# A fused two-block layer stack on one Trainium2 core: layer boundaries computed in token halves

## The chip, the cores and the metric

One core of a Trainium2 chip runs the whole program in one launch. The metric is the device time of an execution in microseconds. Three runs of the kernel before give a median of 3641.07 us, the lowest 3639.11 us, the highest 3645.52 us. Everything that is said of its inside comes from one profiled execution.

## The reference

512 tokens of width 2048 (float32) pass four layers: two of a first kind ("block 0" here), two of a second ("block 1"). Cut to what matters:

```
h = rms_norm(x, g_pre)                  # block 1 also: * (1 + scale) + shift, from silu(c) @ w_mod
proj = h @ w_in                         # 2048 x 5952 (block 0), 2048 x 5648 (block 1)
y = token mixers of proj, gated         # attentions; block 1: window attention, spatial gating, gated linear attention
out = y @ w_out                         # 2048 x 2048
x = x + gain * rms_norm(out, g_post)
```

A layer's norms are over the 2048 columns of each token. So no token's x is known before its whole row of out is there, and no product with the next w_in can use a token before its x is normalised. Different tokens don't depend on each other here.

## The kernel before

**Tiles and panels.** The 512 tokens are four tiles of 128 (t = 0 to 3). A weight matrix is worked through in panels of 512 columns: 12 of w_in and 4 of w_out in a layer of block 0 (NP = 16; panel 1 has only 320 columns), 11 and 4 in block 1 (NP2 = 15). The contraction of 2048 is 16 steps k of 128, taken in 8 pairs j (ND = 8). For a pair, one DMA of 512 KB brings two 128 x 512 weight tiles into one of two buffers of `stage` (RS = 2); ScalarE copies them to `whi` in the format fp32r (L1136), and VectorE writes the remainder stage - whi to `wlo` (L1497). `whi` and `wlo` are rings of four pairs (RH = 4). TensorE then computes, for each k and each token tile, three products into that tile's PSUM bank `LIN[t]` (L714 to L716): x_hi w_lo, x_hi w_hi, x_lo w_hi. A panel is 16 x 4 x 3 = 192 matmuls, and a pair j serves 24 of them. The activations `act_hi` and `act_lo` are made from x (or from the mixed Y) by transposes on TensorE (L733), a copy on ScalarE (L1230, or L1238 for block 1), and a subtraction on VectorE (L1603, or L1614).

**What orders the work.** Every engine runs its own program, written out in order, and semaphores join them. The queue of SyncE issues the weight DMAs: `double` (L561 to L568) waits until `wlo` of the pair two back is written, since that frees the stage buffer. ScalarE and VectorE each walk the same pairs in `panel`: six pairs of their panel, the first two of the next one (LEAD = 2), and then they take the finished banks out of PSUM, for which they wait for TensorE. The side work of the mixers is hung on numbered steps s = 16 p + k (`side1`, `side`).

**A layer's end and start.** `out_panel` squares each bank with a running sum (L1315) and multiplies it by the gain into Y (L1666). After the last panel `residual` (L1669) adds up the sums, finds 1/sqrt in 13 small instructions (`rsqrt`), waits for the old x, which was loaded from HBM into `xs`, and writes the new x into Y (L1675, one instruction a tile). `square_sums` (L1215) stores each tile to HBM and squares it (L1222), `normalise` (L1589) writes x times its 1/sqrt (L1595, eight instructions of 1024 columns), and the first `turns` of panel 0 can run. At the start of the program the same steps follow the loads of c, x and the norm gains. Before the first panel of w_out, the transposes of Y wait in the same manner.

**Others.** GpSimd computes silu(c) @ w_mod through layers 1 and 2 (L2308 to L2328), with a DMA of 256 KB for each of 384 steps. `mod_row_out` on ScalarE stores each finished row of 512 sums to HBM with elements of 4 bytes (L1212), 12 times in each of the two layers of block 0.

## Time and profile before

| | us |
|---|---|
| median of 3 runs (lowest, highest) | 3641.07 (3639.11, 3645.52) |
| profiled execution, its time | 3639.24 |
| its span, first to last instruction | 3637.6 |
| TensorE matmuls busy | 3469.6 (95%) |
| VectorE, ScalarE, GpSimd busy | 1711.3, 1127.8, 1149.0 |
| bytes moved by DMA | 430.92 MB, 118 GB/s on the mean |

The page gives busy time by engine and by group of instructions; "idle before" of a group is the time that its engine stood still just before its instructions, with the releaser that ended it. TensorE is busy nearly all the time, so what counts is where it isn't, and what feeds it.

### The profile page before, as it was taken

The numbers are of one execution on the slowest core, as the hardware profiler recorded it, in microseconds if no ns is written. First come the engines' busy times: TensorE is split into PE (matmuls) and PEld (weight loads), VectorE is DVE, ScalarE is ACT, GpSimd is POOL, SyncE is SP. The second block draws the span as 40 slices with busy tenths as digits, with TensorE's granted clock in tenths as the row PEclk, the third lists the DMA queues.
The fourth block names the chain that finished last, engine by engine and source line by source line (L and its number), as shares of the span: only waits on it lengthen the run. The fifth ranks groups of instructions, "written<-read, shape, count | busy, mean of one in ns | idle before, by whom it ended". The sixth has DMA issues, their size and how long they took to land.

```text
span 3637.6 us, 52700 instructions
## 1 busy us (share of the span) xinstructions
PE 3469.6 (95%) x17181; PEld 2808.8 (77%) x17181; DVE 1711.3 (47%) x2904; ACT 1127.8 (31%) x1918; POOL 1149.0 (32%) x1244
## 2 busy tenths in 40 slices
PE   6999999999799999899997999999997999999998
PEld 5867878878586688788786878877886878877786
DVE  4633376443445235754425335545535435645533
ACT  3122323332221333333323235322323225432221
POOL 5664565664176556666600000012000000002000
PEclk9999999999899999999998999999998999999999
DMA  7544554455364355445633322322433322322342
GB/s 250 139 112 135 122 146 114 131 169 157 113 196 125 99 140 140 124 127 133 210 95 114 99 64 63 94 68 67 165 104 107 99 70 65 96 70 59 121 140 98
DMA packets 197406, 430.92 MB, mean 118 GB/s; under 512 B 33918, under 2 KB 38969, under 8 KB 191016
## 3 DMA queue, kind: packets, MB, share of 16 engines
q1 hardware_dynamic: 146344, 292.60, 27.4%
q0 software_dynamic: 33536, 109.10, 11.2%
q10 hardware_dynamic: 17280, 26.07, 2.0%
q8 instruction: 139, 2.28, 0.3%
q14 instruction: 107, 0.88, 0.1%
HBM read 406.61 MB, written 24.75 MB: 119 GB/s over the span
## 4 chain that ended last, share of the span: by engine, by line
PE 85%; DVE 6%; issue 4%; DMA 3%; ACT 2%; DVEq 0%; ACTq 0%; POOL 0%; SPq 0%; POOLq 0%
PE bank L714 21%; PE bank L716 20%; PE bank L715 20%; PE bank L787 4%; PE bank L807 3%; DMA stage<-in_w_in 2%; PE bank L773 2%; PE bank L796 2%; PE bank L709 1%; PE bank L733 1%; PE bank L711 1%; PE bank L710 1%; PE bank L919 1%; PE bank L1051 1%; PE bank L898 1%
## 5 line engine op out<-in xcount | busy, mean ns | idle before, releaser
L714 PE MATMUL bank<-wlo,act_hi 128*128 128x512 f32 (+1 forms) x3712 | 1498.9, 404 | 16.7 <-DVE wlo L1497 10.1
L716 PE MATMUL bank<-whi,act_lo 128*128 128x512 f32 (+1 forms) x3712 | 1444.2, 389 | 0.0
L715 PE MATMUL bank<-whi,act_hi 128*128 128x512 f32 (+1 forms) x3712 | 1441.9, 388 | 0.0
L1497 DVE TENSOR_TENSOR wlo<-stage,whi 128x1024 fp32r<-128x1024 f32 (+1 forms) x496 | 673.9, 1363 | 725.6 <-ACT whi L1136 723.0
L714 PEld LDWEIGHTS bank<-wlo,act_hi 128*128 128x128 f32 x3712 | 700.8, 189 | 192.8 <-issue 27.2
L716 PEld LDWEIGHTS bank<-whi,act_lo 128*128 128x128 f32 x3712 | 699.9, 189 | 148.0
L715 PEld LDWEIGHTS bank<-whi,act_hi 128*128 128x128 f32 x3712 | 701.5, 189 | 137.3 <-issue 7.7
L1136 ACT ACTIVATE whi<-stage 128x1024 fp32r<-128x1024 f32 (+1 forms) x496 | 513.9, 1044 | 743.4 <-DMA stage<-in_w_in 318.3
L2328 POOL TENSOR_TENSOR macc<-macc,mprod 128x512 f32<-128x512 f32 x360 | 508.5, 1412 | 66.5 <-POOL mprod L2321 66.5
L2321 POOL TENSOR_SCALAR mprod<-wmod,csil 128x512 f32<-128x512 f32 x384 | 307.0, 799 | 342.4 <-DMA wmod<-in_w_mod 280.6
L2366 POOL DMA_DIRECT2D macc<-in_gla_w_gate_up x4 | 2.1, 527 | 1079.3 <-DVE Y L1985 1079.3
L2308 POOL DMA_DIRECT2D wmod<-in_w_mod x384 | 223.0, 581 | 340.6 <-POOL macc L2328 158.9
L2384 POOL TENSOR_TENSOR zone<-zone 128x512 f32<-128x512 f32 x48 | 67.8, 1412 | 390.7 <-DVE zone L2150 390.7
L1261 ACT ACTIVATE zone<-bank 128x512 f32<-128x512 f32 x128 | 76.6, 598 | 235.5 <-PE bank L796 235.5
L733 PE MATMUL bank<-ident,zone 128*128 128x128 f32 x256 | 44.2, 314 | 83.2 <-DVE zone L1595 69.9
L1666 DVE TENSOR_TENSOR Y<-bank,zone 128x512 f32<-128x512 f32 (+1 forms) x64 | 43.3, 692 | 147.9 <-ACT zone L1315 74.5
L709 PE MATMUL bank<-act_hi,wlo 128*128 128x512 f32 x256 | 110.8, 433 | 0.0
L807 PEld LDWEIGHTS bank<-zone 128*128 128x128 f32 x768 | 99.9, 191 | 12.3 <-issue 5.2
L1656 DVE RECIPROCAL ri<-sm 128x1 f32<-128x1 f32 x128 | 20.6, 161 | 188.5 <-PE bank L807 188.2
L733 PEld LDWEIGHTS bank<-ident,zone 128*128 128x128 f32 x256 | 37.2, 164 | 90.6 <-issue 70.6
L807 PE MATMUL bank<-zone 128*128 128x128 f32 x768 | 101.4, 275 | 3.3 <-issue 3.3
L711 PE MATMUL bank<-act_lo,whi 128*128 128x512 f32 x256 | 100.2, 392 | 0.0
(259 smaller groups left out, 3203.5 us busy)
## 6 DMA issues: line engine op xcount, KB each, us to landing
stage<-in_w_in SPq DMA_DIRECT2D x352, 512.0 KB, 3.8
wmod<-in_w_mod POOLq DMA_DIRECT2D x384, 256.0 KB, 3.2
stage<-in_w_out SPq DMA_DIRECT2D x128, 512.0 KB, 3.9
out<-Y ACTq DMA_DIRECT2D x20, 1024.0 KB, 4.8
zone<-out SPq DMA_DIRECT2D x4, 4096.0 KB, 15.3
stage<-in_w_in SPq DMA_DIRECT2D x16, 320.0 KB, 3.8
Y<-in_x SPq DMA_DIRECT2D x4, 1024.0 KB, 10.3
rpb_tiles<-rpb_pad POOLq DMA_DIRECT2D x16, 224.0 KB, 4.7
```

Source lines behind the costliest of these rows:

```text
L709: pe.matmul(out, lo_w[:, tok(t)], hi_x, start=(k == 0), stop=False)
L711: mm = pe.matmul(out, hi_w[:, tok(t)], lo_x, start=False, stop=(k == KC - 1))
L714: pe.matmul(out, hi_x, lo_w, start=(k == 0), stop=False)
L715: pe.matmul(out, hi_x, hi_w, start=False, stop=False)
L716: mm = pe.matmul(out, lo_x, hi_w, start=False, stop=(k == KC - 1))
L787: mm = pe.matmul(bank[4 + u % 2][:, :], lhs, rhs, start=(r == 0), stop=(r == len(parts) - 1))
L807: mm = pe.matmul(bank[7][:, 0:HD], probsT[:, u % 2, tok(kt)], values(br, h, kt), start=(kt == 0), stop=(kt == TT - 1))
L1136: act.activation(whi[:, j % RH, :, 0:width], stage[:, j % RS, :, 0:width], ACT.Copy)\
L1497: dve.tensor_tensor(wlo[:, j % RH, :, 0:width], stage[:, j % RS, :, 0:width], whi[:, j % RH, :, 0:width].bitcast(F32), ALU.subtract).then_ ...
L2308: pool.dma_start(wmod[:, k % 2, :], src.rearrange("o p n -> (o p) n")).then_inc(mod_landed[k % 2].sem, 16)
L2321: pool.tensor_scalar(mprod[:, :], wmod[:, k % 2, :], csil[:, k:k + 1], 0.0, ALU.mult, ALU.add)\
L2328: pool.tensor_tensor(macc[:, ring, :], macc[:, ring, :], mprod[:, :], ALU.add).then_inc(mod_added.sem, 1)
```

## The change

The last two panels of w_out and the first two of w_in of each layer are computed for two token tiles at a time. The program calls one pass over the eight pairs of a weight panel a set. A layer now has NP + 4 (NP2 + 4) sets: at its start w_in panel 0 for tiles 0 and 1, panel 1 for tiles 0 and 1, and both again for tiles 2 and 3; at its end the same with the last two panels of w_out. Each of these eight sets loads and splits all eight weight pairs, and TensorE uses a pair for 12 matmuls.

Around them: the residual and the squares of tiles 0 and 1 stand in the third set of a layer's end (`settle`), their normalisation and transposes in its fourth (`turn_half`); those of tiles 2 and 3 in the first (`resolve`) and second set of the next layer. The eight instructions of `normalise` go from VectorE to ScalarE. In block 1 the ScalarE now writes both the temporary and `act_hi` (two instructions where VectorE had made the copy). The first four transposes of Y are issued inside the last panel of w_in. The small rows of the next layer are loaded and transposed during the third set of the end; at the program's start they are loaded first, then tiles 0 and 1 of x, then weights, then tiles 2 and 3. In block 0 the projections of the latents (jobs J_CQ to J_QPT) move from steps 23 to 46 to steps 32 to 46. The loops over layers are written out.

```diff
+            def layer_end(blk, l):
+
+                w = NPS[blk] - 2
+                if blk == 0:
+                    sp.wait_ge(gated.sem, gated.at(0, l, 4 * TT))
+                    apart(sp)
+                sp.wait_ge(x_saved.sem, x_saved.at(blk, l, 16 * TT))
+                apart(sp)
+                to = (after(blk, l) or (1, 1))[0]
+                for h in range(2):
+                    first = (2 * h + 2 * to) % TT * DM
+                    sp.dma_start(view(first, 2, DM), x_dram[:, 2 * h:2 * h + 2, :]).then_inc(end_in.sem, 16)
+                out_set(blk, l, w + 1, NPS[blk] - 3)
+                if after(blk, l):
+                    sp.wait_ge(job_ev.sem, job_ev.at(blk, l, 1))
+                    apart(sp)
+                    rows_of(*after(blk, l))
+                for h in range(2):
+                    for i in range(2):
+                        out_set(blk, l, NPS[blk] + 2 * h + i, NPS[blk] - 2 + i)
...
+            rows_of(0, 0)
+            sp.dma_start(rows[KC + 6:2 * KC + 6, :], io["c_2"].rearrange("o (k p) -> (o k) p", p=P)).then_inc(boot_dma, 16)
+            for t in range(2):
                 sp.dma_start(Y[:, t, :], x_in[:, t, :]).then_inc(boot_x[t], 16)
...
+            HALF_BANKS = [[((2 * i, 2 * h), (2 * i + 1, 2 * h + 1)) for i in range(2)] for h in range(2)]
+            def layer_start(blk, l, widths, side=None):
...
+                    weights(blk, l, 0, 0, HALF_BANKS[0][0], n0=0)
+                weights(blk, l, 1, 0, HALF_BANKS[0][1], widths[1], at=x_ahead(blk, l, 1))
+                weights(blk, l, 2, 1, HALF_BANKS[1][0], n0=KC)
+                weights(blk, l, 3, 1, HALF_BANKS[1][1], widths[1], side=side)
...
+            def layer_end(blk, l):
+
+                n, to = NPS[blk], after(blk, l)
+                for i in range(2):
+                    weights(blk, l, n + i, n - 2, HALF_BANKS[0][i])
+                at = {}
+                if to:
+                    at[2] = lambda: job0(*to, (KC + 6, 88)[to[0]])
+                if blk == 0:
+                    at[4] = lambda: mod_row_sum(l, MOD_AT[NP - 2])
+                weights(blk, l, n + 2, n - 1, HALF_BANKS[1][0], at=at)
+                if blk == 0:
+                    pe.wait_ge(mod_ev.sem, mod_ev.at(0, l, NIN))
+                if to:
+                    pe.wait_ge(job_ev.sem, job_ev.at(*to, 1))
+                weights(blk, l, n + 3, n - 1, HALF_BANKS[1][1], at=x_ahead(*to, 0) if to else {})
...
+            def turned_x(blk, l, h):
+
+                def go(k):
+                    act.wait_ge(xp_done.sem, xp_done.at(blk, l, KC * h + k + 1))
+                    x = XP[k % 4][:, 0:SEQ // 2]
                     if blk == 0:
...
+                        act.activation(act_hi[:, k, half(h)], x, ACT.Copy, scale=cols[:, k:k + 1]).then_inc(xp_hi.sem, 1)
+                        return
+                    act.wait_ge(xp_free.sem, xp_free.at(1, l, KC * h + k + 1 - 2))
+                    mod = dict(scale=cols[:, k:k + 1], bias=cols[:, KC + k:KC + k + 1])
+                    act.activation(turn_tmp[:, k % 2, half(h)], x, ACT.Identity, **mod)
+                    act.activation(act_hi[:, k, half(h)], x, ACT.Identity, **mod).then_inc(xp_hi.sem, 1)
+                return go
...
+            def resolve(blk, l):
+
+                def between(j):
+                    if j in (5, 7):
+                        x_square(blk, l, 2 + (j - 5) // 2)
+                return dict(between=between, turned=turned_x(0, 0, 0) if (blk, l) == (0, 0) else None)
+
+            def settle(blk, l):
+
+                def between(j):
+                    if j in (5, 7) and after(blk, l):
+                        x_square(*after(blk, l), (j - 5) // 2)
+                    elif j in (5, 7):
+                        x_save(1, 2, (j - 5) // 2)
+                    if j == 6 and blk == 0:
+                        mod_row_out(l, MOD_AT[NP - 2])
+                return dict(between=between)
...
+            def turn_half(blk, l, h):
+
+                go = turned_x(blk, l, h)
+
+                def between(j):
+                    if j in (2, 3):
+                        normalise(blk, l, h, j - 2)
+                    if j == 5 and h == 0:
+                        act.wait_ge(job_ev.sem, job_ev.at(blk, l, 1))
+                    if j >= 5:
+                        four(go, 4 * (j - 5))
+                return dict(between=between, ahead=lambda: four(go, 12))
...
+            def resolve(blk, l):
+
+                def between(j):
+                    if (blk, l) != (0, 0):
+                        before = (0, 0) if (blk, l) == (0, 1) else (0, 1) if l == 0 else (1, 0)
+                        if j == 2:
+                            residual_scale(*before, 1)
+                        if j in (3, 4):
+                            residual(*before, j - 1)
+                return dict(between=between, turned=turned_x(0, 0, 0) if (blk, l) == (0, 0) else None,
+                            ahead=lambda: x_scale(blk, l, 1))
+
+            def settle(blk, l):
+
+                def between(j):
+                    if j == 2:
+                        residual_scale(blk, l, 0)
+                    if j in (3, 4):
+                        residual(blk, l, j - 3)
+                    if j == 6 and after(blk, l):
+                        take_cols(*after(blk, l))
+                return dict(between=between, ahead=(lambda: x_scale(*after(blk, l), 0)) if after(blk, l) else None)
```

How this moves instructions, at three places.

**ScalarE, end of a layer of block 0.** Before, after the last panel (L1315 squares an output bank, L1221 stores x, L1222 squares it):

```order
L1315 ACTIVATE zone,ss<-bank 128x512
L1325 REGISTER_ALU
L1325 COMPARE_AND_BRANCH
L1458 UNCONDITIONAL_BRANCH
L1458 ISA
L1221 DMA out<-Y 128x2048
L1222 ACTIVATE zone,ss<-Y 128x2048
L1218 REGISTER_ALU
L1221 DMA out<-Y 128x2048
L1222 ACTIVATE zone,ss<-Y 128x2048
L1218 REGISTER_ALU
L1221 DMA out<-Y 128x2048
```

Of the change, in the set that is the fourth of a layer's end in block 0's first layer (L1223 is the split, L1370 the normalisation, L1379 the copy of transposed x, L1508 the square of an output bank):

```order
L1223 ACTIVATE whi<-stage 128x1024
L1370 ACTIVATE zone<-Y,rs 128x1024 x2
L1223 ACTIVATE whi<-stage 128x1024
L1370 ACTIVATE zone<-Y,rs 128x1024 x2
L1223 ACTIVATE whi<-stage 128x1024 x2
L1379 ACTIVATE act_hi<-bank,cols 128x256 x4
L1223 ACTIVATE whi<-stage 128x1024
L1379 ACTIVATE act_hi<-bank,cols 128x256 x4
L1223 ACTIVATE whi<-stage 128x1024
L1379 ACTIVATE act_hi<-bank,cols 128x256 x4
L1223 ACTIVATE whi<-stage 128x1024 x2
L1379 ACTIVATE act_hi<-bank,cols 128x256 x4
```

The squares of x stood alone between two panels; normalisation and transposed copies now stand between the splits of the weights.

**ScalarE, fourth set of the end of a layer before a layer of block 1.** Here each transposed piece takes two instructions (L1383 the temporary, L1384 act_hi):

```order
L1223 ACTIVATE whi<-stage 128x1024
L1370 ACTIVATE zone<-Y,rs 128x1024 x2
L1223 ACTIVATE whi<-stage 128x1024 x2
L1383 ACTIVATE zone<-bank,cols 128x256
L1384 ACTIVATE act_hi<-bank,cols 128x256
L1383 ACTIVATE zone<-bank,cols 128x256
L1384 ACTIVATE act_hi<-bank,cols 128x256
L1383 ACTIVATE zone<-bank,cols 128x256
L1384 ACTIVATE act_hi<-bank,cols 128x256
L1383 ACTIVATE zone<-bank,cols 128x256
L1384 ACTIVATE act_hi<-bank,cols 128x256
L1223 ACTIVATE whi<-stage 128x1024
```

Eight of these stand between one split and the next.

**SyncE, end of a layer of block 0.** Of the change (L593 the weights, L640 the old x, L610 the small rows, L666 to L670 w_uq, w_ukv and a table):

```order
L640 DMA zone<-out 128x2x2048 x2
L593 DMA stage<-in_w_out 128x2x512 x8
L610 DMA rows<-in_norm_pre 16x128
L610 DMA rows<-in_b_q_norm 4x128
L610 DMA rows<-in_b_kv_norm 2x128
L593 DMA stage<-in_w_out 128x2x512 x32
L593 DMA stage<-in_w_in 128x2x512 x8
L593 DMA stage<-in_w_in 128x2x320 x8
L666 DMA zone<-in_b_w_uq 128x4x768
L668 DMA zone<-in_b_w_ukv 128x2x1024
L670 DMA zone<-in_rope_b 128x512
```

The loads of w_out after the small rows are 32, for four sets; before there were 16 for the last two panels, and the small rows came after all of them. The loads of w_uq and w_ukv stand behind the first two sets of the next layer; before, behind four pairs of panel 0.

## Rows read from the trace of the kernel before

**Rows 1.** The page, section 1: busy us (share of the span) xinstructions.

```profile
PE 3469.6 (95%) x17181; PEld 2808.8 (77%) x17181; DVE 1711.3 (47%) x2904; ACT 1127.8 (31%) x1918; POOL 1149.0 (32%) x1244
```

**Rows 2.** The waits, longest in total: engine, line, releaser: us, times, longest.

```profile
PE bank L733 <- DVE zone L1595: 69.9, 4, 20.9
```

**Rows 3.** The timeline around a layer boundary: start us, us, engine, line, operation [idle before <-releaser].

```profile
991.12 3.59 PE L733 MATMUL bank<-ident,zone 128*128 128x128 f32 x16 [20.81 <-DVE zone L1595]
```

**Rows 4.** Stretches: us; PE, PEld, DVE, ACT, POOL busy; TensorE clock; DMA share; GB/s.

```profile
38.90:129.50 90.60, 90.44 (x486) 78.92 (x485) 46.80 (x68) 26.49 (x36) 61.30 (x71) 1.00 0.66 195
...
881.90:1092.10 210.20, 183.80 (x897) 156.25 (x897) 91.87 (x135) 60.19 (x86) 76.07 (x83) 0.94 0.51 147
...
1846.80:2054.80 208.00, 184.78 (x843) 153.09 (x842) 86.22 (x131) 63.70 (x86) 0.00 (x0) 0.95 0.36 103
...
2688.90:2897.50 208.60, 185.33 (x834) 153.23 (x834) 86.31 (x131) 63.34 (x84) 0.00 (x0) 0.94 0.33 102
...
3532.10:3637.60 105.50, 87.43 (x386) 71.92 (x384) 35.48 (x42) 21.02 (x34) 0.00 (x0) 0.93 0.29 99
```

**Rows 5.** The same view, a panel with nothing beside it.

```profile
3488.60:3532.10 43.50, 43.50 (x193) 35.89 (x193) 12.15 (x13) 10.87 (x17) 0.00 (x0) 1.00 0.31 97
```

**Rows 6.** The timeline, ScalarE and VectorE in the last panel.

```profile
3583.06 1.06 ACT L1136 ACTIVATE whi<-stage 128x1024 fp32r<-128x1024 f32 x1 [4.39 <-DMA stage<-in_w_out]
...
3577.83 2.36 DVE L1497 TENSOR_TENSOR wlo<-stage,whi 128x1024 fp32r<-128x1024 f32 x2 [0.23 <-ACT whi L1136]
...
3584.24 1.22 DVE L1497 TENSOR_TENSOR wlo<-stage,whi 128x1024 fp32r<-128x1024 f32 x1 [4.04 <-ACT whi L1136]
```

**Rows 7.** The timeline, VectorE before the last panel of w_in in block 1.

```profile
2565.47 1.22 DVE L1497 TENSOR_TENSOR wlo<-stage,whi 128x1024 fp32r<-128x1024 f32 x1
...
2571.88 1.23 DVE L1497 TENSOR_TENSOR wlo<-stage,whi 128x1024 fp32r<-128x1024 f32 x1 [1.96 <-ACT whi L1136]
```

**Rows 8.** Landing of the weight DMAs: 40 to 130, 1000 to 1850, 2000 to 3600 us.

```profile
DMA to landing us min/median/max: 3.2/4.2/10.8
...
DMA to landing us min/median/max: 3.0/4.0/13.9
...
DMA to landing us min/median/max: 3.4/3.7/10.4
```

**Rows 9.** Groups of instructions by shape: busy us, mean ns | idle before.

```profile
L1238 ACT ACTIVATE zone<-bank,cols 128x512 f32<-128x512 f32 x32 | 24.9, 779 | 57.7 <-PE bank L733 41.5 <-DVE zone L1595 9.5 <-DVE act_lo L1614 6.6
...
L1370 ACT ACTIVATE zone<-bank,nmx 128x256 f32<-128x256 f32 x96 | 44.1, 462 | 0.0
...
L1675 DVE SCALAR_TENSOR_TENSOR Y<-Y,rs,zone 128x2048 f32<-128x2048 f32 x16 | 36.6, 2346 | 0.1
...
L1497 DVE TENSOR_TENSOR wlo<-stage,whi 128x640 fp32r<-128x640 f32 x16 | 19.1, 1197 | 9.3 <-ACT whi L1136 8.7 <-DVE ss L1700 0.4 <-DVE rs L1586 0.2
```

**Rows 10.** The timeline around a store of sums (L1212), in the last panel of layer 1.

```profile
926.43 0.40 PE L714 MATMUL bank<-wlo,act_hi 128*128 128x512 f32 x1
...
927.60 0.38 ACTq L1212 DMA_DIRECT2D mod_rows<-mrow  x1
...
941.83 1.23 DVE L1497 TENSOR_TENSOR wlo<-stage,whi 128x1024 fp32r<-128x1024 f32 x1 [10.12 <-ACT whi L1136]
```

**Rows 11.** The same view as rows 4 while w_uq and w_ukv are loaded.

```profile
1000.00:1010.00 10.00, 10.00 (x40) 8.12 (x39) 5.36 (x7) 3.96 (x5) 5.70 (x7) 0.76 1.02 375
```

**Rows 12.** The timeline of the start, ScalarE and TensorE.

```profile
9.90 1.91 ACT L1222 ACTIVATE zone<-Y 128x2048 f32<-128x2048 f32 x1 [1.14 <-DMA Y<-in_x]
...
38.99 0.78 PE L714 MATMUL bank<-wlo,act_hi 128*128 128x512 f32 x1
```

**Rows 13.** The timeline of the end, VectorE.

```profile
3623.49 9.14 DVE L1675 SCALAR_TENSOR_TENSOR Y<-Y,rs,zone 128x2048 f32<-128x2048 f32 x4
```

**Rows 14.** The timeline, TensorE before the first w_out panel of layer 2.

```profile
1750.99 1.09 PE L733 MATMUL bank<-ident,Y 128*128 128x128 f32 x4 [4.93 <-DVE act_lo L1603]
```

**Rows 15.** The groups of rows 9, the transposes of Y.

```profile
L733 PE MATMUL bank<-ident,Y 128*128 128x128 f32 x256 | 37.4, 277 | 14.5 <-DVE act_lo L1603 14.5
```

More of the change, by code:

```diff
@@ L142, in next, with now, after @@
         return self.sem
-    def now(self, blk, l):
-        return self.at(blk, l, self.made)
+    def now(self):
+        return self.made
+def after(blk, l):
+    return ((blk, 1), (1, 0) if blk == 0 else None)[l]
 def tables():
@@ L567, in double, with in_set @@
                 sp.dma_start(stage[:, j % RS, :, 0:width], src.rearrange("o (a p) n -> p (o a) n", p=P))\
                   .then_inc(w_landed[j % RS].sem, 16)
-            def in_panel(l, p, col, width=PW):
-                for j in range(ND):
-                    double(0, l, p, j, io["w_in"], col, width)
-            def out_panel(blk, l, p, w, first=0, last=ND):
+            def in_set(blk, l, w, col, width=PW, first=0):
+                for j in range(first, ND):
+                    double(blk, l, w, j, ("w_in", "w_in_2")[blk], col, width)
@@ L643, in rows_in @@
[L643 to L656 removed]
+                out_set(0, l, NIN + 2, NIN, LEAD)
@@ L1137, in split_hi, with run @@
                    .then_inc(hi_done.sem, 1)
-            def panel(blk, l, p, take, width=PW, after=True, next_width=PW, between=None, turned=None, side=None):
-                s0 = p * KC
-                if turned:
-                    for k in range(2 * LEAD):
-                        turned(k)
+            def run(blk, l, w, width=PW, then=None, between=None, turned=None, ahead=None, take=None, side=None, s0=0):
                 for j in range(LEAD, ND):
-                    split_hi(blk, l, p, j, width)
+                    split_hi(blk, l, w, j, width)
                     if turned:
@@ L1498, in split_lo, with run @@
                                   whi[:, j % RH, :, 0:width].bitcast(F32), ALU.subtract).then_inc(lo_done.sem, 1)
-            def panel(blk, l, p, take, width=PW, after=True, next_width=PW, between=None, turned=None, side=None):
-                s0 = p * KC
-                if turned:
-                    for k in range(2 * LEAD):
-                        turned(k)
+            def run(blk, l, w, width=PW, then=None, between=None, turned=None, ahead=None, take=None, side=None, s0=0):
                 for j in range(LEAD, ND):
-                    split_lo(blk, l, p, j, width)
+                    split_lo(blk, l, w, j, width)
                     if turned:
@@ new lines, in _, with none, gain_landed @@
+            dve.wait_ge(job_ev.sem, job_ev.at(0, 0, 1))
+            four(turned_x(0, 0, 0), 0)
+            def none(l, p):
+                return None
+            for l in range(2):
+                layer_start(0, l, take_latents, side1)
+                for p in range(2, 8):
+                    panel(0, l, p, none, side=side1)
+                turned = turned_y(0, l)
+                for p in range(8, NIN):
+                    panel(0, l, p, take_gate(0), side=side1, ahead=(lambda: four(turned, 0)) if p == NIN - 1 else None)
+                def gain_landed(j):
+                    if j == ND - 1:
+                        dve.wait_ge(gain_in.sem, gain_in.at(0, l, 16))
+                panel(0, l, NIN, take_out_all(0), between=gain_landed, turned=turned)
+                panel(0, l, NIN + 1, take_out_all(0))
+                layer_end(0, l)
```

962 lines of the change are left out of this document (543 added, 419 removed).

## The prediction, made before the changed kernel ran

> **What bounds the kernel now.** I read the engines' busy time first: TensorE works 95% of the span, VectorE and ScalarE under half [rows 1]. So only TensorE's own stretches and its idle time can pay. The list of waits then says where it stands still: its longest entry is the transposes of x that wait for the normalised x, 69.9 us in four places, 20.9 us the longest [rows 2], one of which the timeline shows as 20.81 us [rows 3]. This is what the change goes after. The window view shows what a boundary costs in all. From the start of the last two w_out panels to the end of the first two w_in panels of layer 4 it is 208.6 us, of which TensorE is busy 185.33, and the mean clock is 0.94 [rows 4]. Four panels of 43.5 us [rows 5] are 174.0 us and 16 transposes 3.6 [rows 3], so 31 us are lost: 23.3 of idle time, and 7.7 in matmuls at the lower clock after it. The same stands at the other two boundaries, plus 18.1 us at the end (105.5 less 87.43) [rows 4] and 39 us at the start [rows 12].
>
> Next I read what feeds TensorE. A panel has 192 matmuls in 43.5 us, 0.2267 each [rows 5], so a weight pair, which serves 24, lasts 5.44 us. The loader has two stage buffers. A buffer goes round as follows: DMA 3.7 us at the median [rows 8], split on ScalarE 1.06, remainder on VectorE 1.22 [rows 6], and some 0.4 of handoffs. VectorE's two remainders around one buffer's turn stand at 2565.47 and 2571.88 [rows 7]: 6.4 us for a buffer, **3.2 us for a pair**. The last panel shows it too: a double remainder from 3577.83 and the next at 3584.24 [rows 6]. Against 5.44 the loader rests 40% of the time. That is the cover the change spends.
>
> **The change, set by set.** A half set has 96 matmuls: 2.72 us for a pair, 21.8 us for eight. Each still needs eight pairs from the loader, 8 x 3.2 = 25.6 us. TensorE then waits 3.8 us in every one of 32 such sets (four of them have 320 columns, 13.6 us of matmuls). So I cost each stretch by the loader, and side work on ScalarE, VectorE or the queue that stands between a landing and its remainder by what it adds to the round.
>
> *Start (window of 90.6 us, to 129.5).* Only two tiles are awaited. They land some 1.5 us later than the first does now at 9.90, behind the small rows; two squares of 1.91 [rows 12] end near 13.4; 1/sqrt 3.4; four normalising instructions on ScalarE of 1.15 (the split's 1.06 for the same size [rows 6], 0.09 more for a scale, my estimate); two splits; the first products at 25.5 instead of 38.99 [rows 12]. While GpSimd loads w_mod, a landing takes 4.2 us at the median [rows 8]; with a denser loader I take 7.2 us a buffer, 28.8 us for a set, and 22.5 for one of 320 columns (VectorE's remainder is shorter for it [rows 9]): 102.6 for four. The load of tiles 2 and 3 (2 MB) costs 5, w_uq and w_ukv behind the second set 6 (while they run now, the DMA engines are full at 375 GB/s [rows 11]), the copies of transposes 1.7. End at 140.8 against 129.5: **+11 us**.
>
> *Layers 1 to 2 (210.2 us).* End: 102.4, +3 for w_mod, +11 for two rows of sums, +2.5 for two residual tiles of 2.35 us on VectorE [rows 9], +1.7 = 120.6. The 11 is from the row store: issued at 927.60 just after the panel begins at 926.43, it holds ScalarE's queue or the transfers, and the remainder of the fifth pair comes at 941.83, ready 16.6 us into the panel [rows 10]. A half set wants it after 10.9, so 5.7 us each; a full panel does not notice. Start: 102.6 + 6 + 2.5 + 1.7 = 112.8. The ring and the stage hold five pairs when the half sets begin, which gives back 5 x 0.48 = 2.4. Together 231.0: **+21 us**.
>
> *Layers 2 to 3 (208.0 us).* Block 1's copies are two instructions on ScalarE for a piece. The width 256 with scale and bias isn't in the trace of before. It lies between 0.462 us (a 256-wide one) and 0.779 us (512 wide, same kind) [rows 9]; I take 0.55, nearer the former as the width is the same. That set's ScalarE then has 8 x 1.06 + 4 x 1.15 + 32 x 0.55 + 1.6 = 32.3 us, more than the loader's 25.6: 33.9 in all, +8.3 (between +5 and +15 by the two ends). End 102.4 + 11 + 2.5 + 8.3 = 124.2; start 102.4 + 2.5 + 8.3 + 1 = 114.2; less 2.4 = 236: **+28 us**. *Layers 3 to 4 (208.6 us)*, without row stores: 113.2 + 114.2 - 2.4 = 225.0: **+16.5 us**.
>
> *End (105.5 us).* 102.4 + 2.5 - 2.4, and a tail of 18.1 less two residual tiles (four take 9.14 [rows 13]) = 13.5. Together 116.0: **+10.5 us**.
>
> *Transposes of Y ahead.* Four waits before w_out panels, the one of layer 2 being 4.93 us [rows 14], 14.5 us in all [rows 15]. The matmuls of the last w_in panel lie over them now. With the clock loss in the boundary's proportion (7.7 for 23.3) it is 14.5 + 4.8, **-19 us**. Their cover is the last panel's surplus of 5.44 against 3.2 us a pair.
>
> *At nothing.* Normalisation moved to ScalarE outside the sets counted (31% busy), J_CQ to J_QPT on later steps (full panels, TensorE work unchanged), loops written out.
>
> Sum: 11 + 21 + 28 + 16.5 + 10.5 - 19 = **+68 us**. The span of 3637.6 becomes 3705.6; the profiled execution's own time stands 1.6 above its span and 1.8 under the median of the runs, so I give **3707 us**. The three boundary gaps of some 28 us do close in this; the loader takes more than they give.
>
> The row of landings carries this sum: 3.7 us for 512 KB [rows 8], and by it 3.2 us a pair. The Trainium skill, page "DMA: Bandwidth & Descriptors", section "Anatomy of one DMA — SWDGE (gpsimd) path", gives a transfer a fixed part near 2.0 us and the bytes at 436 GB/s. By it 512 KB would land in 3.2 us (an estimate, and that path is not the queue used here), a pair would take 2.95 us and the kernel come near 3651; the trace's own median disagrees by half a microsecond, and I go by the trace.
>
> **Rivals.**
> - *The loader is quicker than I say, and the kernel gains.* The least landing is 3.0 us [rows 8]. If a dense loader got it always, a buffer would go round in 5.7, a pair in 2.85, a set in 22.8 us, and 28 sets would give back 78 us: about 3629. It decides at 2.9 us a pair, landings of about 3.1. For it: transfers are at 0.29 to 0.36 of the DMA engines in block 1 [rows 4]. Against: in block 1, with nothing else on the queues, the median is 3.7 and the least 3.4 [rows 8]. **0.08**, and 0.05 that it lands within 0.2% (7 us) of before, which is about what a measurement can tell from no change.
> - *The extras hide.* Row stores (22) and w_uq with w_ukv (11 or so) cost nothing, because a loader in arrears absorbs them or they fall elsewhere. For it: the store's hiccup was seen where the ring was being filled. About 3674. **0.20**.
> - *A round of 5.9 us.* Landings of 3.2 us, the least beside w_mod [rows 8], in every half set: 2.95 us a pair, 23.6 a set, 56 us less for 28 sets, 3651. For it, they occur; against it, a median is not a minimum. **0.08**. This is also where the page named above would put the time.
> - *The DMA engines fill in block 0.* They stand at 0.66 with 195 GB/s in the first window [rows 4]; that is full at 295. A third more weight traffic beside w_mod brings 0.9, where landings grow. Nine sets 3.5 us longer, 3737. **0.18**.
> - *The change doesn't close the gaps.* Squares, 1/sqrt, normalisation and the first copies are, with the residual before them, some 24 us in a chain that has two sets, 51 us, to run in. If it is late by a queue's order, 10 us at each boundary: 3737 also. **0.05**.
> - My forecast: **0.36**.
>
> **How the numbers follow.** The bounds of single costs (copies +-7 at four sets, buffer round 6.2 to 6.6, which is -22 or +22) put my own case at 3670 to 3745. With the second, third and fourth rivals the range is **3650 to 3765**; below it lie the first rival and little else. Faster by over 0.2%: 0.08; within: 0.05; slower: 0.87.
>
> **What would show it.** In the changed profile TensorE's first product of a pair in a half set should wait on VectorE's wlo, ScalarE's split on the DMA of the stage; the pair's pitch should be 3.2 us, and four half sets last 102 to 124 us. The 21 us wait on the normalised x should be gone. Block 1's turning sets should last about 33 us, a set with a store of sums 31. TensorE before w_out should not wait. I am wrong if half sets last near 22 us (a loader with room), or if the waits end on something other than wlo.

## The result, and the profile after

The changed kernel takes 3746.66 us (median of 4 runs, 3738.02 to 3758.04) against 3642.60 us for the kernel before on the same chip (3639.11 to 3645.52): a ratio of 1.0288, 95% interval 1.0256 to 1.0320. It is 104 us slower. The profiled execution spans 3749.5 us, 111.9 more than the 3637.6 of before.

TensorE's share hardly moved, and every other engine got more to do. The page, section 1, of the changed kernel (before: [rows 1]):

```profile
PE 3533.7 (94%) x17180; PEld 2823.6 (75%) x17180; DVE 1865.1 (50%) x3156; ACT 1322.7 (35%) x2206; POOL 1155.9 (31%) x1244
```

The list of waits, by engine, line and releaser: us in total, times, longest. The waits on the normalised x, 69.9 us [rows 2], are gone from the boundaries (one of 13.1 us is left at the program's start), and the largest wait of TensorE is now for the remainder of a weight pair:

```profile
PE bank L754 <- DVE wlo L1693: 135.7, 82, 9.9
```

The window view in the columns of [rows 4], over the same five stretches of work:

```profile
23.30:154.10 130.80, 98.07 (x440) 80.98 (x438) 78.34 (x111) 47.52 (x71) 90.77 (x98) 0.88 0.72 230
915.90:1159.60 243.70, 191.24 (x843) 155.34 (x841) 134.19 (x199) 96.58 (x137) 92.64 (x106) 0.89 0.63 194
1927.00:2157.50 230.50, 196.38 (x843) 152.88 (x841) 117.32 (x179) 120.23 (x173) 0.00 (x0) 0.96 0.56 161
2789.00:3003.00 214.00, 195.76 (x835) 151.64 (x833) 117.45 (x179) 119.65 (x170) 0.00 (x0) 0.98 0.57 173
3636.20:3749.50 113.30, 92.83 (x385) 72.04 (x383) 56.24 (x71) 37.27 (x50) 0.00 (x0) 0.94 0.52 167
```

DMA share and GB/s rose in all five, most where GpSimd doesn't load (103 to 161, 102 to 173, 99 to 167 GB/s). TensorE's mean clock fell in the first two (1.00 to 0.88, 0.94 to 0.89) and rose a little in the others. The first stretch is longer by 40 us though it holds less work: 440 of TensorE's instructions against 486, as the projections of the latents moved out.

Cutting the span at the starts of the panels (192 products each, the first two and the last two of a layer by themselves) gives a table that adds up to the span. "First" is the first product. The forecast is that of the prediction's steps.

| us | first product | start | layer 1, panels between | boundary 1-2 | layer 2 | boundary 2-3 | layer 3 | boundary 3-4 | layer 4 | end |
|---|---|---|---|---|---|---|---|---|---|---|
| before | 39.0 | 90.6 | 752.4 | 210.3 | 754.7 | 208.0 | 634.1 | 208.6 | 634.6 | 105.4 |
| after | 23.3 | 130.9 | 761.7 | 243.7 | 767.5 | 230.5 | 631.5 | 214.0 | 633.2 | 113.3 |
| difference | | +24.6 with the first | +9.4 | +33.4 | +12.7 | +22.5 | -2.6 | +5.3 | -1.4 | +7.9 |
| forecast | | +11 | -19 in all four | +21 | | +28 | | +16.5 | | +10.5 |

Three things are to be explained: why half sets cost at all, why block 0's come out dearer and block 1's cheaper than forecast, and why the panels between got longer where they should have got shorter.

**A clean half set.** The second half set at the end of layer 3 has nothing beside it. In the window view TensorE is idle or waiting in 1.9 of 24.74 us. In ScalarE's timeline the splits of the third and the fifth pair, which use one stage buffer, stand 6.12 us apart, and the rows name the DMA as what each waited for:

```profile
2810.78:2835.52 24.74, 22.80 (x98) 17.60 (x96) 11.00 (x10) 9.64 (x12) 0.00 (x0) 1.00 0.55 171
```

```profile
2814.28 1.06 ACT L1223 ACTIVATE whi<-stage 128x1024 fp32r<-128x1024 f32 x1 [1.29 <-DMA stage<-in_w_out]
...
2820.40 1.06 ACT L1223 ACTIVATE whi<-stage 128x1024 fp32r<-128x1024 f32 x1 [2.58 <-DMA stage<-in_w_out]
```

So the round of a buffer is 6.1 us, 3.06 for a pair, where TensorE needs 2.72. The landings from 2780 to 3010 us, the boundary of layers 3 and 4, are what they were (3.7 us at the median [rows 8]):

```profile
DMA to landing us min/median/max: 3.5/3.7/6.7
```

### The profile page after: what moved, and what is told of

Its sections match the earlier page's. It is cut to its first block, busy times and chain, and to the rows that moved or that the text cites. A ratio compares the mean times of both kernels' runs of the same rounds, so it can differ in the third digit from the quotient of the medians.

```text
span 3749.5 us, 47967 instructions
## 1 busy us (share of the span) xinstructions
PE 3533.7 (94%) x17180; PEld 2823.6 (75%) x17180; DVE 1865.1 (50%) x3156; ACT 1322.7 (35%) x2206; POOL 1155.9 (31%) x1244
## 2 busy tenths in 40 slices
DMA packets 232257, 494.65 MB, mean 132 GB/s; under 512 B 36030, under 2 KB 45177, under 8 KB 225896
## 4 chain that ended last, share of the span: by engine, by line
PE 66%; DMA 13%; DVE 12%; ACT 6%; issue 3%; DVEq 0%; SPq 0%; ACTq 0%; POOL 0%; POOLq 0%
PE bank L754 15%; PE bank L756 14%; PE bank L755 14%; DMA stage<-in_w_in 7%; DMA stage<-in_w_out 6%; DVE wlo L1693 5%; PE bank L882 4%; ACT whi L1223 3%; PE bank L902 3%; PE bank L868 2%; PE bank L749 2%; PE bank L751 2%; PE bank L750 2%; PE bank L891 2%; PE bank L1006 1%
## 5 line engine op out<-in xcount | busy, mean ns | idle before, releaser
L754 PE MATMUL bank<-wlo,act_hi 128*128 128x512 f32 (+1 forms) x3712 | 1524.3, 411 | 153.4 <-DVE wlo L1693 135.7
L1693 DVE TENSOR_TENSOR wlo<-stage,whi 128x1024 fp32r<-128x1024 f32 (+1 forms) x624 | 825.5, 1325 | 870.8 <-ACT whi L1223 867.8
L1223 ACT ACTIVATE whi<-stage 128x1024 fp32r<-128x1024 f32 (+1 forms) x624 | 646.5, 1040 | 956.3 <-DMA stage<-in_w_in 455.7
L756 PEld LDWEIGHTS bank<-whi,act_lo 128*128 128x128 f32 x3712 | 709.0, 191 | 151.9
L755 PEld LDWEIGHTS bank<-whi,act_hi 128*128 128x128 f32 x3712 | 711.4, 192 | 137.1 <-issue 7.7
L2635 POOL TENSOR_SCALAR mprod<-wmod,csil 128x512 f32<-128x512 f32 x384 | 314.8, 820 | 427.1 <-DMA wmod<-in_w_mod 243.7
L902 PEld LDWEIGHTS bank<-zone 128*128 128x128 f32 x768 | 100.3, 191 | 12.1 <-issue 4.9
L1444 ACT ACTIVATE zone<-bank,nmx,rsq 128x512 f32<-128x512 f32 x64 | 49.9, 780 | 156.6 <-DVE nmx L1985 156.5
L1444 ACT ACTIVATE zone<-bank,nmx 128x512 f32<-128x512 f32 x64 | 44.1, 689 | 164.1 <-DVE nmx L1987 95.3
L750 PE MATMUL bank<-act_hi,whi 128*128 128x512 f32 x256 | 100.0, 390 | 0.0
## 6 DMA issues: line engine op xcount, KB each, us to landing
zone<-out SPq DMA_DIRECT2D x8, 2048.0 KB, 12.2
```

Source lines behind the costliest of these rows:

```text
L750: pe.matmul(out, hi_w[:, tok(t)], hi_x, start=False, stop=False)
L754: pe.matmul(out, hi_x, lo_w, start=(k == 0), stop=False)
L755: pe.matmul(out, hi_x, hi_w, start=False, stop=False)
L756: mm = pe.matmul(out, lo_x, hi_w, start=False, stop=(k == KC - 1))
L902: mm = pe.matmul(bank[7][:, 0:HD], probsT[:, u % 2, tok(kt)], values(br, h, kt), start=(kt == 0), stop=(kt == TT - 1))
L1223: act.activation(whi[:, j % RH, :, 0:width], stage[:, j % RS, :, 0:width], ACT.Copy)\
```

## Experiments

Each ratio is to the kernel before on the same chip; "after" is the changed kernel, 3746.66 us. The theory: half sets are bound by the loader's round of two buffers, and side work that full panels hid stretches that round. The rivals are given with each run.

**A third stage buffer (e1).** The ring of wlo gives one pair for it.

```diff
-RS, RH = 2, 4
+RS, RH, RL = 3, 4, 3
-        wlo = sb("wlo", [P, RH, 2, PW], F32R)
+        wlo = sb("wlo", [P, RL, 2, PW], F32R)
...
-                sp.dma_start(stage[:, j % RS, :, 0:width], ...).then_inc(w_landed[j % RS].sem, 16)
+                c = order_of(blk, l, w, j)
+                sp.dma_start(stage[:, c % RS, :, 0:width], ...).then_inc(w_landed[c % RS], 16)
```

> The changed kernel with three stage buffers in place of two, paid for by a wlo ring of three pairs in place of four. Theory (the weight loader's round of two buffers, 6.1 us in the changed trace, bounds the half sets): a pair then needs 2.1 us, the clean half sets of block 1 fall from 24.7 to about 21.8 us, TensorE's idle time before wlo falls from 136 us to under 50, and the kernel takes 60 to 90 us less than 3747. Rival (side work on ScalarE and VectorE between the splits, or the DMA engines' own rate, is what half sets wait for): landings grow or the splits stay late, and the time stays above 3730.

Measured: 3622.27 us, ratio 0.9940 (0.9924 to 0.9956), 124 us less than after. TensorE's wait for wlo, and two clean half sets with the turning set of layer 3's end, in which half of the next x is transposed (columns of [rows 4]):

```profile
PE bank L761 <- DVE wlo L1702: 54.6, 31, 6.7
```

```profile
2690.10:2711.90 21.80, 21.80 (x98) 18.02 (x97) 11.42 (x11) 9.67 (x13) 0.00 (x0) 1.00 0.54 170
2711.90:2733.70 21.80, 21.80 (x98) 18.06 (x97) 11.09 (x10) 9.67 (x13) 0.00 (x0) 1.00 0.61 194
2755.70:2786.20 30.50, 27.12 (x129) 21.06 (x128) 19.44 (x37) 27.78 (x47) 0.00 (x0) 1.00 0.51 161
```

TensorE is busy through all of a clean half set, 21.8 us; the second of the two took 24.7 with two buffers, the first 21.8 already. So two buffers made the change lose (e9 below gives the full panels the same loader and shows that they don't gain by it). More than the expected 60 to 90 us came back, and the wait for wlo fell to 54.6 us, not under 50. Half of what came back is in block 0: the start went from 130.9 to 100.7 us, the boundary 1-2 from 243.7 to 211.9. I take it that the third buffer also absorbs late landings and held remainders there, but no run separates that.

**The sums' stores (e3).**

```diff
+                if p >= 10:
+                    act.dma_start(dst.rearrange("o (c i) -> c (o i)", c=P), mrow[:, :]).then_inc(mod_row.sem, 16)
+                    return
```

> The changed kernel with the last two stores of sums of each block 0 layer in pieces of 16 bytes in place of 4, in an order that is not the reader's, so that the modulation of block 1 is computed from wrongly placed values. Theory (the small stores hold the weight transfers, 5.7 us each as predicted): the first and third half set at the end of layers 1 and 2 become 5 to 8 us shorter each, 20 to 30 us in all. Rival (those sets wait for w_mod traffic, the old x and the squares): under 6 us in all.

Measured: 3720.45 us, ratio 1.0203 (1.0181 to 1.0226), 26 us less than after by medians; the boundary 1-2 falls from 243.7 to 234.1 us and 2-3 from 230.5 to 214.7. The first and third half sets of the two layer ends are 6.8 to 8.0 us shorter each (29.8 to 21.8 and 36.2 to 29.4; 29.5 to 21.8 and 38.6 to 31.1), while the fourth of layer 1's end is 5.0 longer. The theory holds. What such a store does shows best in e1. ScalarE's queue issues one at 1918.72 us:

```profile
1918.72 0.37 ACTq L1357 DMA_DIRECT2D mod_rows<-mrow  x1
```

The DMA view from 1921 to 1931 us (GB/s in 40 slices, then issues with KB and median us to landing):

```profile
GB/s 25 66 25 8 41 8 0 0 25 49 25 16 16 25 16 8 25 33 8 33 16 8 8 16 49 25 16 16 0 66 123 213 221 254 369 410 385 434 410 418
...
stage<-in_w_out SPq DMA_DIRECT2D x2, 512.0 KB, 11.6
```

For 7 us the core moves 0 to 66 GB/s, and the two weight loads issued in this window land after 11.6 us at the median. The store is 2 KB in 512 pieces of 4 bytes.

**The row as one product (e6), on e1.** Nothing is left out here: the sum over partitions has the ones as the stationary operand, so the row comes out in one partition.

```diff
+                if p >= 10:
+                    pe.matmul(MSUM[0:1, 0:PW], ones[:, 0:1], macc[:, p % 2, :], start=True, stop=True)...
...
+                    act.dma_start(mod_dram[bass.ds(l, 1), bass.ds(p * PW, PW)], mrow[0:1, :]).then_inc(mod_row.sem, 16)
```

> e1 (half sets, three stage buffers) with the last two rows of sums of each block 0 layer made by one product with a row as result, in place of four with columns, and stored as 2 KB from one partition. Nothing is left out. Theory (e3): the sets with a store lose the stall of 8 us in which weights took 11 us to land, 16 to 26 us in all, to about 3600. Rival (three buffers already hide the stores): within 5 us of 3622.

Measured: 3602.54 us, ratio 0.9874 (0.9851 to 0.9896), 20 us less than e1. The rival falls: even three buffers don't hide the stores.

**The projections back (e2).**

```diff
-for first, steps in ((J_CQ, (32, 32, 33, 33)), (J_QPE, (34, 34, 35, 35)), (J_QN, (36, 37, 38, 39)),
+for first, steps in ((J_CQ, (24, 25, 26, 27)), (J_QPE, (28, 29, 30, 31)), (J_QN, (31, 32, 33, 34)),
```

> The changed kernel with the projections of the latents in steps 24 to 34 again (in the fourth half set of a block 0 layer and the panel behind it) in place of 32 to 39. Theory: their 12.4 us of TensorE work a layer was moved by the change out of a stretch that waits for the loader into panels that TensorE bounds, and cost the changed kernel up to 25 us; the part that comes back into the half set (some 40 matmuls and transposes, 9 us a layer) gives 10 to 18 us, 3747 to about 3732. Rival (my costing at nothing: the work is the same wherever it stands): within 4 us of 3747.

Measured: 3740.96 us, ratio 1.0262 (1.0245 to 1.0278), whose interval overlaps that of after (1.0256 to 1.0320); the spans are 3749.9 and 3749.5. That is neither the expected 10 to 18 us nor, by medians, quite within the rival's 4. The panels between shrink by 10.9 and 7.0 us, and the start and the boundary 1-2 grow by 9.9 and 12.2. Set by set it is plainer: the fourth half set of the start grows by 12.1 and 12.2 us, and the panel behind it shrinks by 13.1 and 13.2. A stretch that waits for the loader didn't hide this work: my theory fell, and the work costs the same in either place. A reason, which no run tests: in the program it stands in the second half of its set, and VectorE takes its results between two remainders.

**Transposes of Y ahead, alone on the kernel before (e4).**

```diff
                 for p in range(4, NIN):
+                    panel(0, l, p, side=side1, at={12: y_ahead} if p == NIN - 1 else {})
```

> The kernel before with one part of the change alone: the first four transposes of Y and their copies are issued inside the last panel of w_in. Theory: the four waits before w_out, 14.5 us, and the lower clock behind them go: 3642.6 falls by 15 to 19 us, to about 3625. Rival (the copies now stand before the last panel's gating on ScalarE and VectorE, and the time comes back there): less than 7 us.

Measured: 3628.05 us against 3644.18, ratio 0.9958 (0.9942 to 0.9973): 16 us less. The group of [rows 15] in this kernel has no idle time left:

```profile
L735 PE MATMUL bank<-ident,Y 128*128 128x128 f32 x256 | 36.4, 272 | 0.0
```

**Is it the loader, or the loader with half sets? (e5, e9).** e5 was meant as the control of e1 and failed as one.

```diff
-RS, RH = 2, 4
+RS, RH, RL = 4, 4, 2
```

> The kernel before with the transposes of Y ahead (as in e4) and a loader of four stage buffers, paid for by a wlo ring of two pairs. Theory (full panels use a pair in 5.44 us, and TensorE waits for wlo 10 us in the whole of the kernel before): the loader gives at most a few us, 3620 to 3630, as e4 within 5 us. Rival (the time that e1 won is a gain of any kernel with more stage buffers): under 3600.

Measured: 4165.21 us, ratio 1.1411 (1.1392 to 1.1430), outside both expectations. A wlo ring of two makes VectorE wait for TensorE before it can write the next remainder, and everything of the mixers is queued behind that wait on VectorE:

```profile
DVE wlo L1508 <- PE bank L716: 2011.5, 428, 10.4
```

e9 is the proper control, with e1's three buffers and a wlo ring of three pairs, e4's transposes, and the loops written out.

> The kernel before with the transposes of Y ahead (e4) and the loader of e1: three stage buffers and a wlo ring of three pairs, its loops over layers and panels written out. Theory (a full panel of 5.44 us a pair has no use for a faster loader): as e4, 3628, within 6 us; then the half sets with the same loader (e1, 3622, and e8, 3591) are worth what lies below it. Rival (the third buffer is a gain of its own): 3600 or less.

Measured: 3622.12 us, ratio 0.9936 (0.9920 to 0.9952). Full panels gain nothing that can be told from e4 (0.9958, 0.9942 to 0.9973). So the third buffer is worth 124 us to half sets and at most a few to full panels. It also shows what e1 (3622.27) says of the change: with a loader that keeps up, but with the row stores and the side work as they are, half sets are level with full panels (0.9940 and 0.9936).

**Side work shared (e7), and w_uq later (e8), on e6.** e7 moves the normalisation back to VectorE, and in block 1 the temporary of even k; e8 moves two DMAs.

```diff
+                        if k % 2 == 0:
+                            dve.tensor_scalar(tmp, XP[k % 4][:, 0:SEQ // 2], cols[:, k:k + 1], cols[:, KC + k:KC + k + 1],
+                                              ALU.mult, ALU.add).then_inc(dve_link.next(), 1)
...
                 in_set(0, l, 2, B_CQ0)
+                sp.dma_start(wuq, ...)
                 in_set(0, l, 3, B_CKV0, B_CKV_W)
+                sp.dma_start(wukv, ...)
```

> e6 with the work of the turning sets shared: the normalisation on VectorE again, and in block 1 the temporary of even k on VectorE. Theory (block 1's four turning sets of 29.4 to 30.5 us in e1 are ScalarE's: 8 splits, 4 normalisations, 32 copies): ScalarE's part falls from 32 to 23 us, and each such set to 23 to 26 us, 15 to 25 us less in all than e6. Rival (VectorE, now at 25 us, or the chain between the two engines takes the place): under 8 us.

> e7 with the load of w_uq after the third set of a block 0 layer and of w_ukv and the table after the fourth, in place of both after the second. Theory (the third set's weights land in 6 to 7.3 us on the mean since 2.75 MB stand before them): 3 to 8 us less a layer, 6 to 15 us less than e7. Rival (the same bytes then hold the fourth set, or the projections wait for them in the next panel): within 4 us of e7.

e7 measured 3602.83 us, ratio 0.9873 (0.9856 to 0.9889), no different from e6. ScalarE's busy time in layer 3's turning set fell from 27.8 to 20.4 us, VectorE's rose from 19.4 to 25.3, and the set stayed at 30.3 (e6: 29.8, e1: 30.5):

```profile
2744.10:2774.40 30.30, 27.24 (x130) 21.08 (x129) 25.28 (x49) 20.36 (x35) 0.00 (x0) 1.00 0.52 161
```

```profile
2759.30 0.56 ACT L1393 ACTIVATE zone<-bank,cols 128x256 f32<-128x256 f32 x1 [0.78 <-DVE act_lo L1873]
...
2763.86 0.56 ACT L1393 ACTIVATE zone<-bank,cols 128x256 f32<-128x256 f32 x1 [0.78 <-DVE act_lo L1873]
```

ScalarE now waits 0.78 us for VectorE's act_lo in three of its groups of copies, and neither of the two engines is full. But the row also shows what I had left out of the expectation: TensorE itself is busy 27.24 of the 30.30 us. A turning set has 32 transposes of x beside its 96 products (130 instructions against 98 in a clean one), and TensorE needs some 27.2 us for them, in e1 as here (27.12). So the expected 23 to 26 us could not be had. Only the last 3.1 us are waits: 1.9 for wlo and 1.2 for act_lo, so the hand-over between ScalarE and VectorE is a small part of the set. The time fits the rival (under 8 us); its reason was not the main one. e8 measured 3591.15 us, ratio 0.9861 (0.9829 to 0.9893), and the same kernel once more (e11, expected at 3585 to 3597) 3597.55, ratio 0.9874 (0.9856 to 0.9891). By medians that is 12 and 5 us less than e7, but e11 ran on another chip, and by the ratios, which allow for the chip, it is 4 us and nothing. The traces do show the two stretches shorter: the start 99.5 and 99.4 us for 103.3, the boundary 1-2 202.3 and 200.6 for 209.8; these two executions were each the fastest of their four. A gain is likely from the traces and not shown by the times.

> e8 once more, in five rounds beside e9 on one chip: its median 3585 to 3597, below e9 by 25 us or more if the half sets pay with this loader.

**What makes block 0's half sets dearer (e10, e12).** Both start from the changed kernel with two buffers.

```diff
+                n = PW if l == 0 and isinstance(p, int) and p == 0 and k < 2 else 16
-                pool.dma_start(wmod[:, k % 2, :], src.rearrange("o p n -> (o p) n")).then_inc(mod_landed[k % 2].sem, 16)
+                pool.dma_start(wmod[:, k % 2, 0:n], src.rearrange("o p n -> (o p) n")[:, 0:n]).then_inc(mod_landed[k % 2].sem, 16)
```

> The changed kernel (two buffers) in which GpSimd loads only the first 16 columns of each w_mod tile after the first two, with the same number of loads and the same products, so that the modulation of block 1 is computed from old values. Theory (in the half sets of block 0 the weights share the DMA engines with w_mod, which is why those sets came out above 28.8 and 25.6 us): the start (130.9 us) and the boundary of layers 1 and 2 (243.7) become 10 to 20 us shorter each, the kernel 20 to 40 us. Rival (their length is that of the row stores, the 2 MB of x, w_uq and the side work alone): under 8 us in all.

Measured: 3741.60 us, ratio 1.0273 (1.0254 to 1.0292). Of 97 MB less traffic (397.62 against 494.65) little comes: 5 us by medians, with overlapping intervals, and in one execution of each 10.1 us in the start and 5.4 in the boundary 1-2. The start alone reaches the theory's lower edge; in the whole the rival (under 8 us) was nearer.

```diff
-                    pool.tensor_scalar(mprod[:, :], wmod[:, k % 2, :], ...)
+                    pool.tensor_scalar(mprod[:, 0:16], wmod[:, k % 2, 0:16], ...)
```

> The changed kernel (two buffers) in which GpSimd multiplies and adds only 16 of the 512 columns of each w_mod tile, while it loads all of them; the modulation of block 1 is left out but for these. Theory (in block 0 VectorE's instructions that come beside GpSimd's are held: the squares' small instructions for 1/sqrt take 1.0 to 1.2 us at times in place of 0.16, a remainder up to 2.3 in place of 1.23, and a half set has no slack for it): the start (130.9 us) and the boundary of layers 1 and 2 (243.7) become 10 us or more shorter each, the boundary of layers 2 and 3, where GpSimd doesn't compute, stays within 4 us of 230.5 (but for noise). Rival (what holds those sets is the DMA traffic and the row stores alone): start and boundary within 5 us.

Measured: 3695.03 us, ratio 1.0140 (1.0120 to 1.0160), 52 us less than after. The start falls by 12.9 us (130.9 to 118.0), boundary 1-2 by 12.5, and the panels between of layers 1 and 2 by 13.7 and 20.4; boundary 2-3, where GpSimd is idle, stays (230.5 and 231.5). The reason is in VectorE's timeline. After, the small instructions for 1/sqrt of two tiles in the second half set of layer 2 (columns as in [rows 3]):

```profile
1078.54 1.05 DVE L1819 TENSOR_SCALAR nv<-ss 128x2 f32<-128x2 f32 x1
1079.62 0.17 DVE L1821 TENSOR_SCALAR nv<-nv 128x2 int32<-128x2 int32 x1
1079.82 1.23 DVE L1823 TENSOR_SCALAR nv<-nv 128x2 int32<-128x2 int32 x1
...
1082.90 1.23 DVE L1828 SCALAR_TENSOR_TENSOR nv<-nv 128x2 f32<-128x2 f32 x1
...
1084.85 1.56 DVE L1693 TENSOR_TENSOR wlo<-stage,whi 128x640 fp32r<-128x640 f32 x1
```

GpSimd at the same time:

```profile
1078.86 0.70 POOL L2635 TENSOR_SCALAR mprod<-wmod,csil 128x512 f32<-128x512 f32 x1
1079.74 1.28 POOL L2642 TENSOR_TENSOR macc<-macc,mprod 128x512 f32<-128x512 f32 x1 [0.18 <-POOL mprod L2635]
...
1082.85 1.26 POOL L2642 TENSOR_TENSOR macc<-macc,mprod 128x512 f32<-128x512 f32 x1 [0.18 <-POOL mprod L2635]
```

VectorE's three long ones end at 1079.59, 1081.05 and 1084.13, each 0.02 or 0.03 us after one of these three (1079.56, 1081.02, 1084.11).

And without GpSimd's computation:

```profile
1045.56 0.16 DVE L1819 TENSOR_SCALAR nv<-ss 128x2 f32<-128x2 f32 x1
1045.76 0.17 DVE L1821 TENSOR_SCALAR nv<-nv 128x2 int32<-128x2 int32 x1
1045.96 0.17 DVE L1823 TENSOR_SCALAR nv<-nv 128x2 int32<-128x2 int32 x1
...
1046.99 0.16 DVE L1828 SCALAR_TENSOR_TENSOR nv<-nv 128x2 f32<-128x2 f32 x1
...
1048.46 0.82 DVE L1693 TENSOR_TENSOR wlo<-stage,whi 128x640 fp32r<-128x640 f32 x1
```

Twelve instructions take 5.8 us after (1078.54 to 1084.32) and 2.4 here (1045.56 to 1047.93), and the next remainder waits behind them. The longest remainder between 20 and 1160 us is 2.34 us after and 1.25 here:

```profile
L1693 DVE TENSOR_TENSOR wlo<-stage,whi x193: 806/1226/2343, 20.1 to 1158.3; 128x1024 fp32r<-128x1024 f32 x161, 128x640 fp32r<-128x640 f32 x32
```

```profile
L1693 DVE TENSOR_TENSOR wlo<-stage,whi x198: 815/1225/1254, 20.4 to 1156.5; 128x1024 fp32r<-128x1024 f32 x166, 128x640 fp32r<-128x640 f32 x32
```

The Trainium skill, page "SBUF — State Buffer", section "SBUF: two separate sides", states that VectorE and GpSimd hold a pair of ports to SBUF in turn, for a whole instruction, and that the other fully blocks; it names VectorE's operations with two inputs from SBUF, as the remainder has, against a GpSimd operation that reads SBUF, as the additions here do. The traces agree on the block and on its lasting until the other engine's instruction is over: VectorE's long ones end with GpSimd's, what grows in these rows does so by 1.1 us at the most, less than GpSimd's 1.28 for one addition, and with GpSimd on 16 columns the longest remainder is 1.25 us. Two of the three small instructions that grew in the rows above have a single input from SBUF; the page ties such ones to VectorE's fast modes, and no run here shows in which mode they ran.

## Why the prediction was right, and where its sum was not

The side, the range (3650 to 3765) and the mechanism held: the boundary gaps closed, as the vanished wait shows, and the loader took more than they gave, as e1 shows. The size was short, +68 against +104 by medians and +112 by the two spans. In part the range held by luck: 3746.66 lies above the 3670 to 3745 that the single costs gave, and what widened the range upward were two rivals at 3737 whose reasons the runs don't bear out. Two terms were some 50 us short, and others, 19 us too high, hid part of it. By the prediction's steps, against the spans:

- *The loader's round, 6.4 us.* It is 6.1, a clean half set 24.7 against 25.6. The landing was right (3.7); the handoffs were taken too long, from rows of a loader that was not pressed. This, with a start from five ready pairs that carried the whole first half set (21.8 us), makes boundary 3-4 +5.3 for +16.5, boundary 2-3 +22.5 for +28, and the end +7.9 for +10.5.
- *Block 1's copies, 33.9 us a turning set.* Right in size: the four turning sets took 32.2, 35.0, 33.4 and 30.6 us. The reason was wrong. I had 32.3 us of work on ScalarE; the copies take 0.58 us each but start 0.45 apart, and ScalarE is busy 28.05 of the 33.40 us. TensorE itself is busy 28.49, since the 32 transposes of x, which my count for the set leaves out, stand in it:

```profile
2863.20:2896.60 33.40, 28.49 (x128) 22.15 (x129) 19.60 (x37) 28.05 (x47) 0.00 (x0) 0.95 0.48 144
```

- *Row stores, 22 us for four.* Right: 26 (e3). The sets with a store and a residual beside it took 36.2 and 38.6 us all the same, where I had named 31 as a sign; without the slow stores they still take 29.4 and 31.1.
- *w_uq and w_ukv, 6 us a layer.* With three buffers the traces show 11 to 13 us for two layers, the times between nothing and 12 (e8, e11). With two buffers it wasn't tried.
- *Transposes of Y, -19 us.* Near: -16 (e4). The 4.8 us of clock loss in it came from a misread row. I had taken 7.7 us in a boundary as matmuls at the lower clock. But the window has 834 instructions of TensorE: 768 products and 64 transposes, and I had counted 16 of those. The other 48 stand in the next layer's first panel, which takes 50.4 us for 43.5:

```profile
2803.70:2854.10 50.40, 50.40 (x239) 41.61 (x238) 25.71 (x38) 19.05 (x25) 0.00 (x0) 0.97 0.33 98
```

  Its first nine products take 3.68 us (2803.67 to 2807.35) where nine at full speed take 2.04. So the lower clock costs 1.6 us at a boundary, and in proportion 1 us at the waits for Y: 15.5 in all, near the 16 measured.
- *The projections at nothing.* This step failed. I had counted the windows of the half sets by the loader alone, so the 12 us of TensorE work that left them was in the panels between and in no term. There it is: layer 1's panels 3 to 5 take 229.8 us for 217.2, and layer 2's 229.9 for 217.5. That is 25 us missing from the sum. With the projections put back (e2) these panels are short again, and the half set before them is as much longer.
- *"With a denser loader I take 7.2 us a buffer" in block 0.* This step failed too, in size and in cause. Start and boundary 1-2 came out 13.6 and 12.4 us above the forecast. I had put block 0's slower rounds down to DMA traffic; e10 takes the most of that traffic away and finds 5 us by medians, 15 in the two stretches of one execution. e12 finds 25 us there (12.9 and 12.5) in VectorE's instructions being held by GpSimd's. That this is so near the 26 missing is partly chance, since the 7.2 us had put some 6 us on the start for traffic (28.8 for 25.6 in two sets). The rival of full DMA engines, which gave nearly this time (3737), was thus wrong in its main reason; its full mark of 295 GB/s also goes against [rows 11], with 375, and against e1, whose start moves 274 at a share of 0.82. A second thing that the sum left out of half sets is TensorE's clock. In the third half set of the start 96 products keep TensorE busy 29.69 us, at a clock of 0.79, where a clean set takes 21.80 at 1.00:

```profile
88.10:126.20 38.10, 29.69 (x96) 22.94 (x97) 24.30 (x30) 10.26 (x14) 25.19 (x28) 0.79 0.66 185
```

  Behind its waits of 5.3, 4.4 and 3.8 us the products start 0.43 us apart in place of 0.227, the lower of the two levels (1.2 and 2.4 GHz). So the clock follows from the waits; how much of the set's length is due to it no run separates.

- *What remains.* 68, with 25 for the projections and 26 for block 0, less 19 for the three boundary and end terms, is 100 of the 112. The other 12 lie in the panels between, layers 1 and 2 above all. These vary without an edit in them: layer 1's take 761.7 us in after and 767.2 in e3, 761.6 in e1 and 758.4 in e6. I leave it open.

**What beats both kernels.** e8 and e11 have half sets, three stage buffers, the row by one product, the copies shared, w_uq later and the transposes of Y ahead: 3591 and 3598 us, 0.986 and 0.987 of the kernel before, and 25 us below the full panels with the same loader (e9, on the same chip as e11). The loader alone brings half sets level with full panels (e1, e9); the step below them came with the row by one product (e6, 20 us). What that product would give to full panels was not tried.

## What to carry to other kernels

Halving what each load feeds doubles the rate that the loader must hold: before cutting work into halves to hide a chain, compute the loader's round over its number of buffers against the time in which the consumer uses one load, and add a buffer first if it is the longer. Count the consumer's own side work too, such as transposes, before blaming the engines that feed it. Work that is moved out of a stretch must be put into the sum where it lands, even if the stretch that it leaves is bound by something else. Side work that is free under a slack producer is not under a tight one: look for the small instructions and small stores that sit between a landing and the buffer's release.

## What the runs showed of the hardware that I had not expected

- A store of 2 KB in 512 pieces of 4 bytes took 8.4 us to land in e1. Beside it the core moved 0 to 66 GB/s for 7 us; three weight loads took 11.0 to 12.0 us in place of 3.7, and a 1 MB store 13.8. Four such stores cost 26 us (e3), 20 us with three buffers (e6).
- GpSimd's multiplications and additions on 512 columns cost this kernel 52 us (e12), by holding VectorE, more than half of them in panels with 5.44 us for a pair. The kernel before has the same computation and the same idle time there: TensorE stood 15.8 and 16.8 us still in its panels between of layers 1 and 2, after 13.3 and 17.2, and without the computation 2.7 and 2.9. How much of it the kernel before would gain was not tried.
- A ring of two pairs for wlo, with four stage buffers, costs the kernel before 14% (e5); a ring of three, with three, costs nothing (e9).
